# Q weights ahead of the late modulation blocks, and the first attention round inside the last scan step

## The chip, the cores and the metric

One Trainium2 chip. The kernel runs on all 8 cores at once, each with its own 64 of the 512 latent tokens. The metric is the device time of one execution in microseconds (us), which is that of the slowest core. Each core has TensorE (PE in the profile; its weight loads are PEld), VectorE (DVE), ScalarE (ACT), GpSimd (POOL), SyncE (SP, which here issues every DMA from one queue) and 16 DMA engines.

## The reference, cut to what matters

Two layers over 512 latent tokens of 1024 features, with 256 context tokens. Layer 0 mixes with a bidirectional gated DeltaNet (4 heads, chunks, a scan over a state) beside grouped-query attention (8 query heads, 2 key heads), from one input projection; layer 1 mixes with a short gated convolution. Every layer has a gated MLP, and norms whose shift, scale and gate ("modulation") come from a conditioning vector.

```python
mod = jnp.split(s_lat @ mod_w[layer] + mod_b[layer], 6, axis=-1)   # 1024 x 6144 weights for each layer
h = modulate(rms_norm(x, norm_mix_pre[layer]), mod[0], mod[1])
p = h @ w_in                                   # k, v, gates, att k, v | DeltaNet q, gate, att q
o_lat, o_ctx = bidir_deltanet(lat_in, ctx_in)  # two directions, a scan over chunks in each
a_lat = dn_output(o_lat, gate, dn_norm)        # rms_norm(o) * w * silu(gate), per head
s = einsum('bqkgd,bskd->bkgqs', q, k) * HD ** -0.5;  p = softmax(s);  o = einsum('bkgqs,bskd->bqkgd', p, v)
y = concatenate([a_lat, b_lat]) @ w_out
x = x + mod[2] * rms_norm(y, norm_mix_post)
x = x + mod[5] * rms_norm(conv_ffn(modulate(rms_norm(x), mod[3], mod[4])))
```

## The kernel before, in words

Every core computes keys and values for all 768 tokens and everything else for a window of 72 tokens of its own. It is written by hand as one program for each engine, tied together by semaphores; every engine, SP's queue too, works strictly in its written order.

**Projection.** Units 0 to 4 of the input projection (keys, values) are split into two parts and run on all tokens. Units 5 to 10 are the "Q units" (DeltaNet q 5 and 6, gate 7 and 8, attention q 9 and 10), run on the window alone. Each has 1 MB of weights, loaded by `window_unit(u)` into one of the 8 KB slots (`Q_SLOT`). TensorE's loop for them, for each unit: wait for its weights, 64 matmul records of two halves (L531, L532), `first_rows(u + 1)` (8 matmuls, L675), `key_products(u + 1)` (8 matmuls, L702). `key_products(k)` waits until VectorE has done `coupled(k - 2)` (L1559), for its PSUM bank. The second tile of unit 7 waits until VectorE has done the convolution of unit 6, `conv(U_Q + 1)`.

**Modulation.** Five of the ten vectors needed later are made of 40 blocks of 512 KB (`mod_load`): ScalarE scales a block (`mod_product`, L1204), GpSimd adds it up (`mod_sum`, L2003), and `mod_load(i)` waits until the sum of block i - 4 is made. `mod_columns(q)` (L571) then turns a sum into columns on TensorE; the fourth and fifth come after unit 10 and end with the semaphore mod_done at 5. The other 40 blocks (numbers 40 to 79, `pe_load`, L447) go straight to TensorE (`mod_block`, L561, 8 matmuls for a block) through seven buffers. Blocks 40 to 44 are used right behind `mod_columns`, then `key_products(11)`, then blocks 45 to 47, and only then the first product of the scan's set-up. ScalarE's `mod_rows_kept(MOD_EARLY)` (L1197) waits for block 47, and its squares, its last gathers of diagonal blocks (L1245) and the norms' roots stand behind it.

**Elimination.** Meanwhile VectorE inverts 32 x 32 blocks in 31 steps of two operations (L1631, L1634). `coupled(8)` stands behind step 18, `coupled(9)` behind step 23.

**Scan.** Six steps, each with two directions. `in_scan(s, part)` places blocks 48 to 79 in steps 1 to 4. In the last step (s = 5) nothing of a next chunk is prepared.

**Attention.** Two rounds. `att_scores` (L914), `largest` (L1770), `max_turned` (L925), `row_max` (L1775), `max_rows` (L933), `lowered` (L1781, L1786), exponentials (L1323), `att_out` (L950: sums, then values), `reciprocal_sums` (L1794), `attended` (L1800). `values_turned` (L901) turns V, which ScalarE copies to `Vt` (L1309). `delta_out` (L1888, L1891, L1895) is the gated norm of the DeltaNet output.

**The rest.** From `out_units` on, TensorE works through 96 weight units (output projection, MLP 0, short convolution, MLP 1), which `unit(u)` loads into a ring of 17 slots; the first slots come free one after another during the scan and the attention.

## Time and profile before

| | |
|---|---|
| time, median of 3 runs | 721.78 us (719.96 to 721.87) |
| the profiled execution, its own time | 715.65 us |
| its spans, first to last instruction | 699.0 to 713.2 us over the cores; core 3 the slowest, core 0 has 712.9 us |
| busy on the profile's page | TensorE 77%, VectorE 43%, ScalarE 33%, GpSimd 21% |
| DMA | 158.87 MB, mean 223 GB/s |

The span counts from a core's first instruction to its last; the time of the execution is 2.45 us more than the longest span. A share of busy time is a mean over stages that have different limits, so what the change is worth is read in its two stages, 170 to 285 us and 385 to 430 us, from who waits for whom. Times below are from the start of the core's own span.

### The profile page before, as it was taken

To read this page: it belongs to the slowest core of one execution; us is meant where nothing else is said; L and a number is where in the kernel's file an instruction comes from. 1 tells how busy PE (TensorE), PEld (TensorE's weight loads), DVE (VectorE), ACT (ScalarE), POOL (GpSimd) and SP (SyncE) were. 2 spreads that over 40 slices of the span, in tenths; PEclk is the share of its full clock that TensorE was granted. 3 is DMA by queue.
4 is the path that set the end of the run, shared out by engine and by line. 5 is a ranking of instruction groups with operands and counts; after the bars stand their busy time and mean duration, and the time that the engine had idled before them with its cause. 6 is when DMAs were issued, how large, how long until landed. Compare 5 with 4: busy or idle time off the path is not lost.

```text
span 712.9 us, 19878 instructions; the slowest of 8 cores (699.0 to 713.2 us)
## 1 busy us (share of the span) xinstructions
PE 548.9 (77%) x8980; PEld 490.8 (69%) x8980; DVE 303.5 (43%) x733; ACT 234.0 (33%) x496; POOL 146.7 (21%) x94
## 2 busy tenths in 40 slices
PE   1439969899965496898999967778776676687796
PEld 0117759898865375787888857778766675687786
DVE  0439445064489968975644462312200311222201
ACT  2315385885684661101112233211101210321112
POOL 1100034726643642135532200000000000000000
PEclk9968998699987786889999969889989899889999
DMA  8961736446618890043662599998999999788830
GB/s 241 337 203 45 198 127 207 119 177 196 233 60 311 250 314 30 1 136 125 215 237 85 194 321 335 331 352 312 294 322 341 342 341 323 286 266 278 279 131 19
DMA packets 30468, 158.87 MB, mean 223 GB/s; under 512 B 3760, under 2 KB 4528, under 8 KB 19504
## 3 DMA queue, kind: packets, MB, share of 16 engines
q1 hardware_dynamic: 30384, 157.61, 66.6%
q8 instruction: 70, 1.15, 0.7%
q14 instruction: 14, 0.11, 0.1%
HBM read 157.30 MB, written 0.29 MB: 221 GB/s over the span
## 4 chain that ended last, share of the span: by engine, by line
PE 55%; DVE 16%; issue 10%; DMA 8%; ACT 7%; SPq 3%; POOL 1%; DVEq 0%; POOLq 0%
PE ps L531 17%; PE ps L532 15%; DMA w_raw<-in_hyb 7%; DVE blocks_inv L1634 3%; DVE sub_prod L1631 3%; PE ps L561 3%; PE ps L820 2%; PE ps L675 2%; PE ps L843 2%; ACT blocks L1245 1%; PE ps L822 1%; PE ps L571 1%; PE ps L538 1%; PE ps L539 1%; PE ps L540 1%
## 5 line engine op out<-in xcount | busy, mean ns | idle before, releaser
L531 PE MATMUL ps<-h_win,ring 128*64 128x72 f32 x1792 | 133.0, 242 | 20.9 <-issue 14.9
L531 PEld LDWEIGHTS ps<-h_win,ring 128*64 128x64 f32 x1792 | 130.0, 152 | 23.6 <-issue 23.6
L532 PE MATMUL ps<-h_win,ring 128*64 128x72 f32 x1792 | 133.1, 242 | 16.4 <-issue 16.4
L532 PEld LDWEIGHTS ps<-h_win,ring 128*64 128x64 f32 x1792 | 129.9, 152 | 17.1 <-issue 17.1
L2003 POOL TENSOR_TENSOR mod_acc<-mod_acc,mod_blk 128x1024 f32<-128x1024 f32 x35 | 83.0, 2373 | 138.5 <-ACT mod_blk L1204 135.3
L532 PE MATMUL ps<-mid,ring 128*64 128x72 f32 x704 | 50.5, 234 | 11.8 <-issue 11.8
L532 PEld LDWEIGHTS ps<-mid,ring 128*64 128x64 f32 x704 | 48.8, 144 | 9.3 <-issue 9.3
L531 PEld LDWEIGHTS ps<-mid,ring 128*64 128x64 f32 x704 | 48.7, 144 | 7.3 <-issue 7.3
L531 PE MATMUL ps<-mid,ring 128*64 128x72 f32 x704 | 50.4, 234 | 3.8 <-issue 3.8
L1458 DVE SCALAR_TENSOR_TENSOR gate<-ps,vec,gate 128x71 f32<-128x71 f32 x88 | 21.6, 287 | 66.3 <-ACT gate L1368 65.5
L1204 ACT ACTIVATE mod_blk<-mod_blk,cvec 128x1024 f32<-128x1024 f32 x35 | 38.9, 1139 | 15.0 <-DMA mod_blk<-in_mod_w 15.0
L1917 DVE RECIPROCAL rstd_post<-rstd_post 128x72 f32<-128x72 f32 x4 | 2.4, 602 | 93.2 <-ACT rstd_post L1347 93.2
L1634 DVE TENSOR_TENSOR blocks_inv<-blocks_inv,sub_prod 128x31 f32<-128x31 f32 (+15 forms) x62 | 38.3, 618 | 2.1
L1368 ACT ACTIVATE gate<-ps,vec 128x72 f32<-128x72 f32 x44 | 11.7, 316 | 81.1 <-PE ps L532 81.1
L1339 ACT ACTIVATE squares<-ps 128x72 f32<-128x72 f32 x32 | 7.4, 230 | 93.2 <-PE ps L532 93.2
L1631 DVE TENSOR_TENSOR sub_prod<-blocks_inv,blocksT 128x31 f32<-128x31 f32 (+15 forms) x62 | 33.6, 542 | 0.9
L592 PE MATMUL ps<-mod_raw_a,cvec 128*32 128x512 f32 x64 | 13.1, 944 | 21.6 <-DMA mod_raw_a<-in_mod_w 21.6
L2023 POOL TENSOR_TENSOR dn_xt<-blocksT,const 128x512 f32<-128x512 f32 x12 | 18.3, 1533 | 52.7 <-DVE blocksT L1639 28.4
L675 PE MATMUL ps<-const,dn_small 128*128 128x128 f32 x176 | 25.9, 294 | 4.1 <-DVE S L1704 2.2
L531 PE MATMUL ps<-h_window,q_raw 128*64 128x72 f32 x192 | 16.9, 256 | 14.6 <-DMA q_raw<-in_hyb 10.4
L538 PE MATMUL ps<-h_hi,w_hi 128*128 128x512 f32 x64 | 26.5, 415 | 1.7 <-DVE conv_right L1474 1.7
L531 PEld LDWEIGHTS ps<-h_window,q_raw 128*64 128x64 f32 x192 | 15.6, 163 | 15.9 <-DMA q_raw<-in_hyb 10.7
(298 smaller groups left out, 1337.5 us busy)
## 6 DMA issues: line engine op xcount, KB each, us to landing
ring<-in_up SPq DMA_DIRECT2D x44, 1024.0 KB, 11.5
ring<-in_down SPq DMA_DIRECT2D x32, 704.0 KB, 6.0
mod_blk<-in_mod_w SPq DMA_DIRECT2D x40, 512.0 KB, 6.4
pe_blk<-in_mod_w SPq DMA_DIRECT2D x40, 512.0 KB, 6.1
ring<-in_sc_in SPq DMA_DIRECT2D x12, 1024.0 KB, 11.1
mod_raw_a<-in_mod_w SPq DMA_DIRECT2D x8, 1024.0 KB, 25.6
q_raw<-in_hyb SPq DMA_DIRECT2D x6, 1024.0 KB, 10.1
w_raw<-in_hyb SPq DMA_DIRECT2D x5, 1024.0 KB, 8.8
```

What stands on the lines that cost most here:

```text
L531: mm(dst[0:H64], w[:, 0:H64], x, start=start, stop=stop)
L532: return mm(dst[H64:P], w[:, H64:P], x, start=start, stop=stop)
L538: mm(dst, hi, xh[:, k, :], start=k == 0, stop=False)
L561: n = mm(mod_bank[B32 * j:B32 * (j + 1)], cvec[:, k, :], pe_blk[pe_place(i)][:, MW * j:MW * (j + 1)], start=k == 0, stop=k == KC - 1)
L675: i = mm(bank(b, P, h * P), smallv[:, 0, n, 4 * d + h:4 * d + h + 1].to_broadcast([P, P]), C(C_TRI + d), start=True, stop=True)
L820: i = mm(bank(4 + d, P, h * P), vT[:, h, chunk(k)], C(C_NEG), start=True, stop=k < 2)
L1204: nc.scalar.activation((mod_place(i) if k else mod_acc[q % 2])[:, :], mod_place(i)[:, :], ACT.Copy, scale=cvec[:, k, 0:1]).then_inc(sem("m ...
L1458: return V.scalar_tensor_tensor(out=dst, in0=src, scalar=w, in1=dst, op0=ALU.mult, op1=ALU.add)
L1631: V.tensor_tensor(p, x[:, 0:j + 1, j:j + 1].to_broadcast(shape), f[:, j, j + 1:B32].unsqueeze(1).to_broadcast(shape), ALU.mult).then_inc(s ...
L1634: V.tensor_tensor(x[:, 0:j + 1, j + 1:B32], x[:, 0:j + 1, j + 1:B32], p, ALU.subtract).then_inc(sem("elim"), 1)
L2003: G.tensor_tensor(mod_acc[q % 2][:, :], mod_acc[q % 2][:, :], mod_place(i)[:, :], ALU.add).then_inc(sem("mod_sum"), 1)
L2023: G.tensor_tensor(dst[:, :, :].rearrange("p h (q j) -> p h q j", j=B32), a, mask, ALU.mult).then_inc(sem("ex"), 1)
```

## The change

1. SP's order for the Q weights. Before: unit 6, modulation blocks 28 to 33, units 7, 8, 9, blocks 34 to 39, unit 10. After: units 6 and 7, blocks 28 to 31, unit 8, blocks 32 and 33, unit 9, blocks 34 and 35, unit 10, blocks 36 to 39.
2. The last two of the seven buffers of `pe_load` lie where the modulation sums lay, not in slot 0. Blocks 45 and 46, the first in them, now wait for mod_done at 5, before for the end of unit 9.
3. The ring's slots are taken in another order. Unit 0 (1 MB) is issued ahead of block 47, unit 1 behind block 55, the others in the former place; units 2 and 3 wait for the last modulation block, unit 4 for the scan's last inverse, unit 5 for the DeltaNet output.
4. V is turned ahead of the scan (into other PSUM banks, into the place of `av`), and copied by ScalarE behind its last roots.
5. In the last scan step: `att_scores(0)` where V was turned, `max_turned(0)` where the scores were, `max_rows(0)` ahead of the last output product. VectorE has `largest(0)`, `row_max(0)` and `lowered(0)` inside the step. ScalarE has the first exponentials ahead of the squares. `att_scores(1)` stands ahead of the sums of squares.
6. `delta_out` is cut in two: the reciprocal (`delta_scaled`) behind `lowered(1)`, the 8 other operations behind `reciprocal_sums(1)`.

```diff
-          enumerate([x_at + 4 * K, x_at + 8 * K, slot_at[2], slot_at[4], slot_at[4] + 4 * K, slot_at[0], slot_at[0] + 4 * K])]
+          enumerate([x_at + 4 * K, x_at + 8 * K, slot_at[2], slot_at[4], slot_at[4] + 4 * K, R + 34 * K, R + 42 * K])]
...
                 elif i == MOD_PE + 5:
-                    sp.wait_ge(sem("tile"), 2 * (U_SPLIT + 5))
+                    sp.wait_ge(sem("mod_done"), MOD_EARLY)
...
-            for u in range(U_SPLIT + 1, U_G):
+            for u in range(U_SPLIT + 1, U_G + 1):
                 window_unit(u)
-            for i in range(28, 34):
+            for i in range(28, 32):
                 mod_load(i)
-            for u in range(U_G, U_WOUT - 1):
-                window_unit(u)
-            for i in range(34, MOD_PE):
+            window_unit(U_G + 1)
+            for i in range(32, 34):
+                mod_load(i)
+            window_unit(U_AQ)
+            for i in range(34, 36):
                 mod_load(i)
             window_unit(U_WOUT - 1)
+            for i in range(36, MOD_PE):
+                mod_load(i)
...
                 if u == 0:
+                    sp.wait_ge(sem("tile"), 2 * (U_AQ + 1))
+                if u == 1:
+                    sp.wait_ge(sem("Z"), z_count(1, 0, 1))
+                if u == 2:
                     sp.wait_ge(sem("mod_used"), N_MOD - MOD_PE)
-                if u == 1:
+                if u == 4:
                     sp.wait_ge(sem("XF"), 2 * NT)
-                if u == 4:
+                if u == 5:
                     sp.wait_ge(sem("oe"), 2)
...
-            for i in range(MOD_PE + 7, N_MOD):
+            unit(0)
+            for i in range(MOD_PE + len(pe_blk), MOD_PE + 2 * KC):
                 pe_load(i)
-            for u in range(B_UNITS):
+            unit(1)
+            for i in range(MOD_PE + 2 * KC, N_MOD):
+                pe_load(i)
+            for u in range(2, B_UNITS):
                 unit(u)
...
                 for d in range(2):
                     residual(k + d)
                 if not more:
-                    values_turned()
+                    att_scores(0)
                 scores(k)
...
                     mod_columns(len(MOD_VECS) - 1)
-                    att_scores(0)
+                    for g in range(A_KV):
+                        max_turned(0, g)
...
                 if not more:
                     for g in range(A_KV):
-                        max_turned(0, g)
+                        max_rows(0, g)
                 outputs(k + 1)
...
-            for g in range(A_KV):
-                max_rows(0, g)
+            att_scores(1)
             for h in range(HEADS):
                 pe.wait_ge(sem("osq"), h + 1)
...
+            for g in range(A_KV):
+                exponentials(0, g)
             act.wait_ge(sem("oe"), 2)
             for h in range(HEADS):
                 nc.scalar.activation(tmp[h][:, 0:NQ], oT[:, h, :], ACT.Square).then_inc(sem("osq"), 1)
-            for g in range(A_KV):
-                exponentials(0, g)
...
-            delta_out()
-            for g in range(A_KV):
                 largest(1, g)
             reciprocal_sums(0)
             for g in range(A_KV):
                 row_max(1, g)
             for g in range(A_KV):
                 lowered(1, g)
+            delta_scaled()
             attended(0)
             reciprocal_sums(1)
+            delta_out()
             attended(1)
```

## Rows read from the trace of the kernel before

**Rows 1.** Spans and granted TensorE clock of the cores.
```profile
core 0: 712.9 us, clock 0.888
...
core 3: 713.2 us, clock 0.892
```

**Rows 2.** Waits, core 3, 196 to 262 us: total, times, longest.
```profile
PE ps L531 <- DMA q_raw<-in_hyb: 14.2, 2, 11.9
...
PE ps L702 <- DVE dn_l L1559: 5.2, 1, 5.2
```

**Rows 3.** Timeline of TensorE, core 3: start, length, instruction, idle before it.
```profile
239.72 2.08 PE L702 MATMUL ps<-kT 128*128 128x128 f32 x8 [5.17 <-DVE dn_l L1559]
244.11 0.38 PE L531 MATMUL ps<-h_window,q_raw 128*64 128x72 f32 x1 [2.31 <-DMA q_raw<-in_hyb]
...
249.14 4.60 PE L571 MATMUL ps<-const,mod_acc 128*128 128x1 f32 x32
253.66 4.49 PE L561 MATMUL ps<-pe_blk,cvec 128*32 128x256 f32 x40
...
259.32 1.50 PE L561 MATMUL ps<-pe_blk,cvec 128*32 128x256 f32 x24
```

**Rows 4.** Timeline of TensorE, core 0.
```profile
245.65 2.07 PE L702 MATMUL ps<-kT 128*128 128x128 f32 x8 [9.79 <-DVE dn_l L1559]
...
251.37 3.63 PE L571 MATMUL ps<-const,mod_acc 128*128 128x1 f32 x32
...
259.95 1.50 PE L561 MATMUL ps<-pe_blk,cvec 128*32 128x256 f32 x24
```

**Rows 5.** Timeline of VectorE, core 3: the elimination ahead of coupled(8).
```profile
228.23 0.42 DVE L1634 TENSOR_TENSOR blocks_inv<-blocks_inv,sub_prod 128x255 f32<-128x255 f32 x1
228.69 2.47 DVE L1631 TENSOR_TENSOR sub_prod<-blocks_inv,blocksT 128x252 f32<-128x252 f32 x1
```

**Rows 6.** Timeline of SP, core 3: DMA issues.
```profile
234.26 4.57 SPq L447 DMA_DIRECT2D pe_blk<-in_mod_w  x7
```

**Rows 7.** Timeline of ScalarE and VectorE, core 3, behind block 47.
```profile
260.89 0.38 ACT L1197 ACTIVATE mod_rows<-ps 128x256 f32<-128x256 f32 x1 [6.90 <-PE ps L561]
...
266.75 1.25 DVE L1619 STREAM_TRANSPOSE blocksT<-blocks 128x1024 f32<-128x1024 f32 x1 [4.34 <-ACT blocks L1245]
```

**Rows 8.** One 512 KB block issued alone at 160.40 us, core 3.
```profile
DMA to landing us min/median/max: 3.7/3.7/3.7
```

**Rows 9.** Three stretches of core 3; the last two figures are DMA share and GB/s.
```profile
171.20:176.70 5.50, 5.50 (x49) 5.50 (x48) 5.10 (x13) 2.08 (x3) 4.82 (x2) 1.00 1.00 382
...
245.00:257.70 12.70, 12.70 (x134) 10.28 (x131) 10.55 (x29) 6.22 (x15) 2.54 (x2) 0.63 0.87 290
...
257.70:269.10 11.40, 7.37 (x100) 5.65 (x92) 3.59 (x10) 6.99 (x16) 5.95 (x6) 0.80 0.88 328
```

**Rows 10.** Timeline of TensorE, core 4: block 47 there.
```profile
249.99 0.64 PE L561 MATMUL ps<-pe_blk,cvec 128*32 128x256 f32 x8 [2.33 <-DMA pe_blk<-in_mod_w]
```

**Rows 11.** The last scan step and the attention, core 3: timeline of TensorE and VectorE.
```profile
407.50 3.25 PE L914 MATMUL ps<-aq,ak 64*128 64x144 f32 x24 [1.03 <-DVE PT L1786]
...
410.32 1.95 DVE L1888 RECIPROCAL head_rstd<-head_rstd 128x288 f32<-128x288 f32 x1 [2.87 <-ACT head_rstd L1331]
410.68 2.32 PE L950 MATMUL ps<-PT,const 128*64 128x144 f32 x24
...
416.73 0.68 DVE L1775 TENSOR_REDUCE max_of_row<-ps 72x2 f32<-72x256 f32 x2
...
421.73 3.15 PE L950 MATMUL ps<-PT,const 128*64 128x144 f32 x24 [3.48 <-ACT PT L1323]
...
424.63 2.16 PE L950 MATMUL ps<-PT,Vt 128*64 128x144 f32 x24
...
424.92 1.06 DVE L1794 RECIPROCAL rden<-ps 128x144 f32<-128x144 f32 x1 [4.03 <-PE ps L950]
...
426.83 0.31 DVE L1800 TENSOR_TENSOR mix<-ps,rden 128x144 f32<-128x144 f32 x1 [0.86 <-PE ps L950]
```

More of the change, by code:

```diff
@@ L170, in hybrid_trunk @@
         cosT, sinT = region("cosT", SEQ, 58), region("sinT", SEQ, 60)
-        oT = view(place("oT", HEADS * NQ, F32, slot_at[1]), "p (h t) -> p h t", t=NQ)
+        oT = view(region("oT", HEADS * NQ, 33.25), "p (h t) -> p h t", t=NQ)
         S = [view(region(f"S{d}", HEADS * P, 65 + 2 * d), "p (h t) -> p h t", t=P) for d in range(2)]
@@ L208, in hybrid_trunk @@
         ring = [place(f"ring{i}", KC * UW, F32, a0) for i, a0 in
[L209 to L210 removed]
+                enumerate([slot_at[i] for i in (0, 1, 2, 4, 3, 5)] + [R + K * a for a in (0, 8, 16, 24, 56, 64, 72, 80)]
+                          + [R + K * a for a in (32, 40, 48)])]
         mix = view(place("mix", KC * NQ, F32, x_at), "p (c t) -> p c t", t=NQ)
@@ L479, in _ @@
                 mod_load(i)
-            for u in range(U_SPLIT + 1, U_G):
+            for u in range(U_SPLIT + 1, U_G + 1):
                 window_unit(u)
-            for i in range(28, 34):
+            for i in range(28, 32):
                 mod_load(i)
-            for u in range(U_G, U_WOUT - 1):
-                window_unit(u)
-            for i in range(34, MOD_PE):
+            window_unit(U_G + 1)
[3 more added lines that the diff above has]
+            for i in range(34, 36):
                 mod_load(i)
             window_unit(U_WOUT - 1)
-            for i in range(MOD_PE, MOD_PE + 7):
+            for i in range(36, MOD_PE):
+                mod_load(i)
+            for i in range(MOD_PE, MOD_PE + len(pe_blk)):
                 pe_load(i)
@@ L513, in unit @@
                        else A["up1"][u - B_UP1] if u < B_DOWN1 else A["down1"][u - B_DOWN1])
-                sp.dma_start(ring[u % RING][:, 0:src.shape[1]], src).then_inc(sem(f"load{u % RING}"), 16)
-            for i in range(MOD_PE + 7, N_MOD):
+                sp.dma_start(ring[u % RING][:, 0:src.shape[1]], src).then_inc(sem(f"load{ring_sem(u)}"), 16)
+            unit(0)
+            for i in range(MOD_PE + len(pe_blk), MOD_PE + 2 * KC):
                 pe_load(i)
-            for u in range(B_UNITS):
+            unit(1)
+            for i in range(MOD_PE + 2 * KC, N_MOD):
+                pe_load(i)
+            for u in range(2, B_UNITS):
                 unit(u)
@@ L811, in residual @@
                 d = k % 2
+                if k == 0:
+                    pe.wait_ge(sem("Va"), 1)
                 if k >= 2:
@@ L880, in _, with values_turned @@
             pe.wait_ge(sem("ev_a"), 2 * HEADS)
+            def values_turned():
+                pe.wait_ge(sem("M"), 2 * NT)
+                for n in range(NT):
+                    i = tr(bank(4 + n // 4, P, P * (n % 4)), av[:, n * P:(n + 1) * P], ident)
+                i.then_inc(sem("Vatr"), 1)
             for d in range(2):
@@ L896, in _ @@
             late_norm_rows(3)
-            def values_turned():
-                pe.wait_ge(sem("XF"), 2 * NT)
-                for n in range(NT):
-                    i = tr(bank(2 + n // 4, P, P * (n % 4)), av[:, n * P:(n + 1) * P], ident)
-                i.then_inc(sem("Vatr"), 1)
             def att_scores(r):
@@ L1005, in _ @@
             i.then_inc(sem("Vatr"), 1)
-            att_scores(1)
             att_out(0)
@@ L1014, in unit_in @@
             def unit_in(u):
-                pe.wait_ge(sem(f"load{u % RING}"), 16 * (EARLIER[u % RING] + u // RING + 1))
+                n = ring_sem(u)
+                pe.wait_ge(sem(f"load{n}"), 16 * (EARLIER[n] + u // RING + 1))
             def wcol(u, k, r):
@@ L1807, in _ @@
                 intra(k)
+                if not more:
+                    for g in range(A_KV):
+                        largest(0, g)
                 eliminate_more(1)
@@ L1816, in _ @@
                 V.tensor_tensor(vnb[1][:, :, :], pbank(5), per(6, CHUNK_ORDER[1][s], 1), ALU.mult).then_inc(sem("vn1"), 1)
+                if not more:
+                    for g in range(A_KV):
+                        row_max(0, g)
                 intra(k + 1)
@@ L1826, in _ @@
                     rope(s - 1)
-                if not more:
-                    for g in range(A_KV):
-                        largest(0, g)
                 out_part(k)
@@ L1838, in _ @@
                     late_normed(6)
+                if not more:
+                    for g in range(A_KV):
+                        lowered(0, g)
                 out_part(k + 1)
@@ L1882, in late_norm_weights, with delta_scaled @@
                 post_weights(3, 1, 5, V_FFNPOST + KC).then_inc(sem("norm_w"), 1)
-            def delta_out():
+            def delta_scaled():
                 dve.wait_ge(sem("ev_a"), 2 * HEADS + 1)
@@ L1888, in delta_out @@
                 V.reciprocal(onorm[:, :], onorm[:, :]).then_inc(sem("orc"), 1)
+            def delta_out():
                 dve.wait_ge(sem("orc"), 1)
@@ L1897, in _ @@
             for g in range(A_KV):
-                row_max(0, g)
-            for g in range(A_KV):
-                lowered(0, g)
-            delta_out()
-            for g in range(A_KV):
                 largest(1, g)
```

17 lines of the change are left out of this document (8 added, 9 removed).

## Prediction

> **What bounds the kernel now.** I read first the spans of all cores [rows 1]: cores 0 and 3 end together, 0.3 us apart, so what the change does to each of them counts. Then I read the waits of TensorE in the stretch of the Q units. On core 3 it waited 14.2 us for Q weights, 11.9 of them ahead of unit 7, and 5.2 us for VectorE's `coupled(8)` [rows 2]. The timeline shows what the last of these waits are worth: key_products(10) ended at 241.80, and unit 10 began at 244.11, 2.31 us later, when its weights came [rows 3]. On core 0 the same unit began with no wait for weights: there key_products(10) had waited 9.79 us for VectorE and ended at 247.72 [rows 4]. So the Q weights set this stage on one kind of core and VectorE on the other. Of the eight cores I count three (3, 5, 6) of the first kind.
>
> The instant that all later work hangs on I call M: the end of the fourth and fifth `mod_columns`. It is 253.74 on core 3 (249.14 + 4.60) and 255.00 on core 0 (251.37 + 3.63) [rows 3, 4]. Block 47 is used up at 260.82 and 261.45 [rows 3, 4], that is M + 7.1 and M + 6.5. ScalarE then wakes from a wait of 6.90 us for just this block, and VectorE waits 4.34 us more for ScalarE's gathers behind it [rows 7]. Whatever delays block 47 delays the scan. The end of the attention is the second place [rows 11]. From 426 us on TensorE never waits for a weight unit (none stands in its waits), so where ring units are loaded is worth nothing by itself.
>
> **The Q weights, step by step.** The 11.9 us ahead of unit 7 are not to be had: its second tile needs the convolution of unit 6, which VectorE makes behind elimination step 9 at about 221 us, and unit 7 ended at 224.2. Then key_products(10) needs `coupled(8)`. VectorE is never idle in the elimination, and its operations take 2.47 us instead of 0.42 each time GpSimd adds a block [rows 5]. The sum of blocks is the same after the change and comes a little earlier, so `coupled(8)` comes no earlier; one more slow operation ahead of it costs 2.05 us. What is left on core 3 is the wait of 2.31 us, and a better clock: on core 0, with no such wait, `mod_columns` took 3.63 us instead of 4.60, and unit 10 took 2.8 instead of 4.1. That is 4.6 us at most and nothing at least; I take the middle, M 2.4 us earlier on core 3. On core 0 I take 0.
>
> **What is made late.** Before, SP issued blocks 40 to 46 in one go from 234.26 [rows 6], long before M, and block 47 as soon as block 40 was used, 1.1 us behind M. After, block 45 waits for M itself. Behind it in SP's queue stand block 46, cos and sin (256 KB each), ring unit 0 (1 MB), and then block 47: 0.5 + 0.5 + 0.25 + 0.25 + 1 + 0.5 MB, 3.15 million bytes. A block issued alone lands after 3.7 us [rows 8]; at 382 GB/s its 524,288 bytes are 1.4 us, which leaves 2.3 us before the bytes flow. Blocks 45 and 46 are thus there at about M + 5 and hardly late, since 40 to 44 and key_products(11) take TensorE to M + 5.6 (259.32 less 253.74) [rows 3]. Block 47 is late. The stretches of full load moved 382, 290 and 328 GB/s [rows 9]; the nearest in place is the second, the next is the third. The bytes take 8.2 us, 10.8 us or 9.6 us, so block 47 lands at M + 10.5, + 13.1 or + 11.9; I take the last. With 0.6 us for its matmuls it is used at M + 12.5, against M + 7.1 and M + 6.5: 5.4 us later on core 3 (4.0 to 6.6), 6.0 on core 0 (4.6 to 7.2).
>
> The landing order was nearly that of issue in this queue. The Trainium skill (DMA: Bandwidth & Descriptors, "Bandwidth") has about 358 GB/s for a core whose neighbour on the same HBM streams too; by that the block would land at M + 11.1, 0.8 us sooner than by my row, inside its bounds.
>
> TensorE idles some 6 us ahead of block 47, and what follows runs at the lower of its two clock levels. Core 4 has a small case of it, a wait of 2.33 us for block 47 [rows 10]. From its block 47 (250.6) to its first scan product (273.4) it took 22.8 us, core 3 21.9. I add 0.9 us (0 to 0.9).
>
> Turning V ahead of the scan costs nothing: six transposes (0.8 us) fall into TensorE's 4 us of waiting for VectorE at 265.5 to 269.5 us, and ScalarE's copy (0.8 us) into its idle time up to 284. Without that cover it would be 1.6 us. Unit 1 behind block 55 delays block 56 by 2.5 us; that lands then at about 317 and is used at 332. The new wait of block 45 has behind it every later DMA, and of these only block 47 is due soon.
>
> **The attention.** In the last step `att_scores(0)` moves up by 4.7 us, VectorE's maxima fill its gaps, and the second `lowered(0)` ends at about 404.9 instead of 407.4. The DeltaNet output comes 1.7 us later (405.2 for 403.5), because VectorE lowers first. The squares, their sums and the root follow, so that the root is ready at 409.3 instead of 410.2, and `att_out(0)`, which waits for it, starts at 409.4 instead of 410.68: 1.3 us earlier. Now the gain: before, VectorE made the reciprocal of 1.95 us and the rest of `delta_out` ahead of `largest(1)`, and `row_max(1)` came at 416.73 [rows 11]. After, `largest(1)` is done while `att_out(0)` runs; `max_turned(1)` follows `att_out(0)` at 413.1, and `row_max(1)` starts at 413.6, 3.1 us earlier. The chain from there to `att_out(1)` is as before (5.0 us, 416.73 to 421.73), so that starts at 418.6. It takes 3.15 us for the sums and ends 5.06 us behind its start: 423.7. Behind the sums VectorE has now 1.06 us of reciprocal and the 8 operations of `delta_out` (1.6 us, 412.31 to 413.91) ahead of `attended(1)`, more than TensorE's second half covers, 2.16 us [rows 11]. The output projection thus starts at 424.5 instead of 426.5, and no longer waits 0.2 us inside for `attended(1)`: a gain of 2.2 us. It is 0.9 if `att_scores(1)` runs at the low clock (3.25 us as now, 1.7 taken) and holds up the sums of squares, and 3.7 if `att_out(1)` runs at the high one until VectorE bounds.
>
> **Sum.** Core 3: + 5.4 + 0.9 - 2.4 - 2.2 = + 1.7 us, 714.9. Core 0: + 6.0 + 0.9 - 0 - 2.2 = + 4.7, 717.6. The profiled execution would be 4.4 us longer at its slowest core (717.6 for 713.2). In other executions a core of either kind can be the last, so I take the mean of 1.7 and 4.4, + 3.0 us. Its own time was 715.65, the median of the runs shown 721.78, which is 6.1 us above; I add the difference to the median: 724.8 us. The rest of the kernel is taken as unchanged: at its start five ring units are outstanding both before and after.
>
> **Rivals.** (a) Faster: M moves on every core. If `coupled(8)` comes earlier, because fewer adds stand ahead of it, and the clock stays high, M is 4.6 us earlier, and block 47 at 382 GB/s costs 4.0: - 4.6 + 4.0 - 2.2 = - 2.8 us, 719.0. It decides once M gains 2 us or more on cores of both kinds at that rate. For it: 9.8 us of waiting on core 0. Against: VectorE has no idle time there. (b) No change: block 47 passes unit 0. The Trainium skill (DMA: Bandwidth & Descriptors, "Queues, rings and completion order") has completion out of the order of issue. As a mechanism here: cos, issued behind block 46, landed 0.8 us ahead of it at 254.3. If all of unit 0 is passed, block 47 lands 2.7 us sooner, M + 9.2: core 3 - 1.0, core 0 + 2.0, mean + 0.5: 722.3. Against it: 0.8 us is all that this row shows for 256 KB. (c) Slower still: 290 GB/s and the tail's lower gain: + 7.2 + 0.9 - 0.9 = + 7.2 us on core 0: 729.0. (d) The Q order does nothing, since VectorE bounds, and the rest is as forecast: core 3 is + 4.1, like core 0: 726.2; this lies within my forecast.
>
> **Chances.** Forecast, (d) with it, 0.45; (a) 0.20; (b) 0.20; (c) 0.15. The measurement tells 0.3% (2.2 us) from no change. Faster takes (a) and a little of (b): 0.22. Slower takes (c) and most of the forecast: 0.53. Same: 0.25. The range of 8 in 10 goes from 718.5, which holds (a), to 729, (c). The forecast's own range is 722.5 to 727.5.
>
> **What the profile after would show.** Block 45 issued at M, block 47 landed 10 to 13 us behind it, TensorE waiting 5 us or more for it, ScalarE's L1197 later by as much. Unit 10 directly behind key_products(10) on all cores, which still wait for `coupled(8)`. `row_max(1)` some 25 us behind the last `residual` instead of 28, and `delta_out` ahead of `attended(1)`. I am wrong if block 47 lands by M + 8, if M comes 4 us earlier on all cores, or if the tail gains more than 4 us.

## Result, and the profile after

The changed kernel took 725.6 us (median of 5 executions, 724.51 to 739.41), the kernel before 719.96 us (718.66 to 721.87) beside it. The ratio is 1.0074, 95% interval [1.0044, 1.0105]: 5.3 us slower. One of the five (739.41) had one die disturbed and is left out of the ratio. The forecast was 724.8 us, 3.0 us slower; in later runs on another chip the same kernel was 4.5 us slower (below, the second set). The profiled execution took 727.75 us. These are spans and clocks of some of its cores; core 6 is the slowest and the one that the page shows [rows 1 for before].

```profile
core 0: 712.0 us, clock 0.866
...
core 6: 726.0 us, clock 0.854
```

The waits of TensorE from 196 to 270 us (total, times, longest), on core 6:

```profile
PE ps L545 <- DVE qT L1474: 15.0, 2, 10.8
PE ps L575 <- DMA pe_blk<-in_mod_w: 8.9, 3, 5.6
PE ps L716 <- DVE dn_l L1575: 5.0, 1, 5.0
```

and on core 0, in the same stretch:

```profile
PE ps L545 <- DVE qT L1474: 14.5, 2, 11.1
...
PE ps L575 <- DMA pe_blk<-in_mod_w: 4.8, 1, 4.8
```

No wait for `q_raw` is left [rows 2]. Its 14.2 us have become a wait for VectorE's `qT` (15.0 us on core 6, where core 3 waited 2.0 us for `qT` before), as the forecast had it. New are the waits for `pe_blk`. The timeline of TensorE on core 6 (start, length, instruction, idle before it) shows M, the end of the fourth and fifth `mod_columns`, at 248.28 + 3.63 = 251.91, and then block 45, block 46 and block 47 one by one, each behind a wait of its own:

```profile
248.28 3.63 PE L585 MATMUL ps<-const,mod_acc 128*128 128x1 f32 x32
251.85 3.46 PE L575 MATMUL ps<-pe_blk,cvec 128*32 128x256 f32 x40
...
258.19 0.64 PE L575 MATMUL ps<-pe_blk,cvec 128*32 128x256 f32 x8 [1.27 <-DMA pe_blk<-in_mod_w]
...
260.86 1.08 PE L575 MATMUL ps<-pe_blk,cvec 128*32 128x256 f32 x8 [2.03 <-DMA pe_blk<-in_mod_w]
...
267.58 1.08 PE L575 MATMUL ps<-pe_blk,cvec 128*32 128x256 f32 x8 [5.63 <-DMA pe_blk<-in_mod_w]
```

Block 47 is used up at 268.7, M + 16.7. On core 0 M is 243.7, blocks 45 and 46 came in time, and block 47 is used up at M + 11.7:

```profile
240.02 3.63 PE L585 MATMUL ps<-const,mod_acc 128*128 128x1 f32 x32
...
248.60 1.07 PE L575 MATMUL ps<-pe_blk,cvec 128*32 128x256 f32 x16
...
254.44 0.97 PE L575 MATMUL ps<-pe_blk,cvec 128*32 128x256 f32 x8 [4.76 <-DMA pe_blk<-in_mod_w]
```

The other engines pay with it [rows 7]: on core 6 ScalarE now waits 12.18 us where it waited 6.90, and VectorE 4.80 us behind ScalarE's gathers.

```profile
268.73 0.38 ACT L1214 ACTIVATE mod_rows<-ps 128x256 f32<-128x256 f32 x1 [12.18 <-PE ps L575]
```

```profile
275.83 1.25 DVE L1635 STREAM_TRANSPOSE blocksT<-blocks 128x1024 f32<-128x1024 f32 x1 [4.80 <-ACT blocks L1262]
```

Why the two cores differ stands in SP's queue and in the windows. SP's issues on core 6, and then on core 0 (start, time of the group, what):

```profile
251.95 1.06 SPq L450 DMA_DIRECT2D pe_blk<-in_mod_w  x2
253.06 0.42 SPq L500 DMA_DIRECT2D cosT<-in_cos  x1
253.53 1.47 SPq L501 DMA_DIRECT2D sinT<-in_sin  x1
255.04 2.01 SPq L524 DMA_DIRECT2D ring<-in_w_out  x1
257.10 5.24 SPq L450 DMA_DIRECT2D pe_blk<-in_mod_w  x7
```

```profile
243.69 0.81 SPq L450 DMA_DIRECT2D pe_blk<-in_mod_w  x2
...
245.49 0.44 SPq L524 DMA_DIRECT2D ring<-in_w_out  x1
245.97 9.80 SPq L450 DMA_DIRECT2D pe_blk<-in_mod_w  x8
```

Block 47 was issued 2.3 us behind M on core 0 and 5.2 us behind it on core 6, where the descriptors of sin and of unit 0 took SP 1.47 and 2.01 us instead of 0.4. In stretches of 2.5 us and more from M on, the last two figures are DMA share and GB/s, core 6 first:

```profile
251.95:254.45 2.50, 2.50 (x36) 1.40 (x39) 2.33 (x10) 2.42 (x8) 0.00 (x0) 0.70 0.19 15
254.45:256.95 2.50, 2.47 (x16) 1.50 (x8) 2.36 (x7) 2.06 (x4) 0.00 (x0) 0.61 0.90 247
...
259.45:261.95 2.50, 1.08 (x8) 0.20 (x8) 0.26 (x1) 0.00 (x0) 2.50 (x2) 0.57 1.08 329
261.95:267.54 5.59, 0.00 (x0) 0.00 (x0) 0.00 (x0) 0.00 (x0) 4.20 (x5) 0.50 0.98 298
```

```profile
243.69:246.19 2.50, 2.50 (x32) 1.31 (x35) 2.29 (x10) 2.41 (x9) 0.00 (x0) 0.64 0.63 154
246.19:248.69 2.50, 2.50 (x24) 1.49 (x20) 2.36 (x8) 2.40 (x4) 0.00 (x0) 0.68 1.00 390
248.69:251.19 2.50, 0.98 (x16) 0.33 (x16) 2.50 (x5) 0.00 (x0) 1.40 (x1) 1.00 1.07 439
```

Core 0 gets up to 439 GB/s, core 6 at most 329. The cores fall into two groups of four: on 0, 2, 5 and 7 M is 243.7 to 247.9 and block 47 lands at M + 10.7 to 11.3; on 1, 3, 4 and 6 M is 250.5 to 252.8 and it lands at M + 13.3 to 15.6. In each of the pairs 0 and 1, 2 and 3, 4 and 5, 6 and 7 one core is early and one late. The Trainium skill (HBM Reference, "Specifications (TRN2)") has two cores of a pair share their memory's bandwidth, about 425 GB/s for one that streams alone and 358 for each of two. The 439 GB/s of the early core are 3% above the first figure, in a stretch of 2.5 us whose DMA share reads 1.07, so the rate is read a little high. The 247 to 329 of the late one lie below its share, and no run here changed only the neighbour, so this cause is argued and not shown.

**The attention.** On core 0 it went as forecast, and further: the second round's scores, the sums and `att_out(0)` run at the high level of the clock, and `row_max(1)` (L1791) starts 23.4 us behind the last step's first `residual` (387.4), where it was 28.2 us [rows 11].

```profile
403.79 1.74 PE L931 MATMUL ps<-aq,ak 64*128 64x144 f32 x24 [0.69 <-DVE PT L1802]
...
407.26 1.69 PE L967 MATMUL ps<-PT,const 128*64 128x144 f32 x24 [0.69 <-ACT head_rstd L1347]
...
410.80 0.75 DVE L1791 TENSOR_REDUCE max_of_row<-ps 72x2 f32<-72x256 f32 x2 [0.75 <-PE ps L942]
...
414.73 1.94 DVE L1910 RECIPROCAL head_rstd<-head_rstd 128x288 f32<-128x288 f32 x1
...
416.98 3.15 PE L967 MATMUL ps<-PT,const 128*64 128x144 f32 x24 [4.59 <-DVE mix L1816]
```

The last two lines hold a place that the forecast missed: `att_out(1)` waits for `attended(0)` (the mix, L1816), and that now stands behind the reciprocal of 1.94 us. It starts 6.2 us behind `row_max(1)` and not 5.0. On core 6 the granted clock is at its low level (0.50) from 413.4 to 420.2; two matmuls of `outputs` (L875) take 0.64 us there and 0.39 before it, and the second scores 2.94 for 1.74:

```profile
412.46 0.39 PE L875 MATMUL ps<-dn_qg,S 128*128 128x72 f32 x2
...
414.17 0.64 PE L875 MATMUL ps<-dn_qg,S 128*128 128x72 f32 x2
...
417.72 2.94 PE L931 MATMUL ps<-aq,ak 64*128 64x144 f32 x24
```

From the last step's first `residual` to the output projection it is 38.0 to 38.4 us on all cores before, and after 35.4 us on the four early cores, 37.9 on cores 1, 4 and 6, and 40.7 on core 3.

The table is read from the timelines of all eight cores of the one profiled execution of each kernel (means, us): M; from M until block 47 is used up; from M to the first `residual`; from there to the first `residual` of the last step; from there to the output projection; from there to the end. The last column is the measured ratio to the kernel before, of the same chip.

```
                            M   block47  first res  last res  outproj   end    ratio
before                  249.5     6.9      29.2      107.1     38.1   282.5     1
changed                 248.9    14.0      36.6      108.2     37.0   285.7   1.0074
e5_changed_again        248.0    14.3      37.1      108.5     37.2   280.9   1.0063
e7_two_blocks_ahead     249.0    17.6      40.2      108.7     36.9   282.7   1.0107
e1_unit0_last           247.6    10.8      33.2      108.2     36.9   282.3   1.0023
e6_cos_sin_early        247.0     8.7      30.9      108.3     39.6   281.8   1.0012
e2_blocks_as_before     248.0     6.5      29.7      108.1     38.2   279.6   0.9993
e4_attention_alone      249.0     7.2      29.4      108.7     37.0   281.4   0.9988
e3_q_order_alone        248.3     6.6      29.7      108.3     38.3   284.3   1.0021
e9_second_gap_alone     248.9     6.8      29.4      107.4     36.3   291.4   1.0031
e12_first_gap_alone     248.6     6.4      29.4      107.1     37.0   285.0   0.9971
e8_gaps_filled          247.6     6.9      29.6      108.1     35.2   284.0   0.9943
e11_filled_delta_earlier 249.2    6.7      29.2      106.8     34.2   288.9   0.9964
e10_before_filled       252.1     7.0      28.9      107.1     38.6   286.5   1.0045
```

### The profile page after: what moved, and what is told of

Its sections match the earlier page's. It is cut to its first block, busy times and chain, and to the rows that moved or that the text cites. A ratio compares the mean times of both kernels' runs of the same rounds, so it can differ in the third digit from the quotient of the medians.

```text
span 726.0 us, 19880 instructions; the slowest of 8 cores (706.3 to 726.0 us)
## 1 busy us (share of the span) xinstructions
PE 568.0 (78%) x8980; PEld 508.0 (70%) x8980; DVE 302.6 (42%) x733; ACT 233.8 (32%) x496; POOL 146.5 (20%) x94
## 4 chain that ended last, share of the span: by engine, by line
PE 59%; DVE 13%; issue 9%; DMA 8%; ACT 6%; SPq 3%; POOL 1%; DVEq 0%; POOLq 0%
PE ps L546 18%; PE ps L545 16%; DMA w_raw<-in_hyb 7%; DVE sub_prod L1647 3%; DVE blocks_inv L1650 3%; PE ps L575 2%; PE ps L552 2%; PE ps L689 2%; PE ps L553 2%; PE ps L554 2%; PE ps L836 2%; PE ps L859 2%; DMA pe_blk<-in_mod_w 1%; PE ps L585 1%; PE ps L838 1%
## 5 line engine op out<-in xcount | busy, mean ns | idle before, releaser
L545 PE MATMUL ps<-h_win,ring 128*64 128x72 f32 x1792 | 137.9, 248 | 19.1 <-issue 13.2
L545 PEld LDWEIGHTS ps<-h_win,ring 128*64 128x64 f32 x1792 | 134.7, 157 | 21.6 <-issue 21.5
L546 PE MATMUL ps<-h_win,ring 128*64 128x72 f32 x1792 | 138.1, 248 | 14.4 <-issue 14.3
L546 PEld LDWEIGHTS ps<-h_win,ring 128*64 128x64 f32 x1792 | 134.6, 157 | 15.4 <-issue 15.4
L545 PE MATMUL ps<-mid,ring 128*64 128x72 f32 x704 | 55.7, 248 | 7.4 <-issue 7.4
L546 PEld LDWEIGHTS ps<-mid,ring 128*64 128x64 f32 x704 | 54.0, 157 | 9.7 <-issue 9.7
L546 PE MATMUL ps<-mid,ring 128*64 128x72 f32 x704 | 55.8, 248 | 5.7 <-issue 5.7
L545 PEld LDWEIGHTS ps<-mid,ring 128*64 128x64 f32 x704 | 53.8, 157 | 4.3 <-issue 4.3
L1474 DVE SCALAR_TENSOR_TENSOR gate<-ps,vec,gate 128x71 f32<-128x71 f32 x88 | 21.6, 287 | 71.6 <-ACT gate L1384 70.8
L1384 ACT ACTIVATE gate<-ps,vec 128x72 f32<-128x72 f32 x44 | 11.7, 317 | 82.0 <-PE ps L546 82.0
L1650 DVE TENSOR_TENSOR blocks_inv<-blocks_inv,sub_prod 128x31 f32<-128x31 f32 (+15 forms) x62 | 36.3, 585 | 2.1
L575 PE MATMUL ps<-pe_blk,cvec 128*32 128x256 f32 x320 | 23.4, 413 | 8.9 <-DMA pe_blk<-in_mod_w 8.9
L689 PEld LDWEIGHTS ps<-const,dn_small 128*128 128x128 f32 x176 | 23.5, 206 | 5.2 <-DVE S L1720 2.4
## 6 DMA issues: line engine op xcount, KB each, us to landing
ring<-in_up SPq DMA_DIRECT2D x44, 1024.0 KB, 11.1
```

What stands on the lines that cost most here:

```text
L545: mm(dst[0:H64], w[:, 0:H64], x, start=start, stop=stop)
L546: return mm(dst[H64:P], w[:, H64:P], x, start=start, stop=stop)
L575: n = mm(mod_bank[B32 * j:B32 * (j + 1)], cvec[:, k, :], pe_blk[pe_place(i)][:, MW * j:MW * (j + 1)], start=k == 0, stop=k == KC - 1)
L689: i = mm(bank(b, P, h * P), smallv[:, 0, n, 4 * d + h:4 * d + h + 1].to_broadcast([P, P]), C(C_TRI + d), start=True, stop=True)
L1474: return V.scalar_tensor_tensor(out=dst, in0=src, scalar=w, in1=dst, op0=ALU.mult, op1=ALU.add)
L1650: V.tensor_tensor(x[:, 0:j + 1, j + 1:B32], x[:, 0:j + 1, j + 1:B32], p, ALU.subtract).then_inc(sem("elim"), 1)
```

## Experiments

**First set: one part alone, or one part undone.** The kernel before took 715.85 us on this chip (median of 35 executions).

`e1_unit0_last`, from the changed kernel:

```
-            unit(0)
-            for i in range(MOD_PE + len(pe_blk), MOD_PE + 2 * KC):
-                pe_load(i)
-            unit(1)
-            for i in range(MOD_PE + 2 * KC, N_MOD):
+            for i in range(MOD_PE + len(pe_blk), N_MOD):
                 pe_load(i)
-            for u in range(2, B_UNITS):
+            for u in range(B_UNITS):
                 unit(u)
```

> The changed kernel, with ring units 0 and 1 issued behind the last modulation block instead of ahead of blocks 47 and 56; blocks 45 and 46 still wait for M. Theory 1 (what stands ahead of block 47 in SP's queue is the loss): the 1 MB of unit 0 is gone from in front of block 47, which took 3.1 us in the changed kernel where the queue ran at its full rate (sin landed at 250.06 us, unit 0 at 253.14 on core 0) and more on the cores whose M comes late. Block 47 is used 8.5 to 9 us behind M on the cores with an early M (11.7 to 12.4 in the changed kernel) and 11 to 13 on the others (14.5 to 16.7). The time comes down by 3 to 4 us, to 1.5 to 2.5 us above the kernel before. Theory 2 (the loss is a lower granted clock in the output and feed-forward stages, which has nothing to do with the order of the loads): block 47 comes earlier as above but the time stays 4 us or more above the kernel before, with mean clocks again near 0.87 where the kernel before has 0.89.

Measured: 717.3 us, ratio 1.0023 [0.9992, 1.0053]. Block 47 is used at M + 9.4 to 9.8 on four cores and M + 10.6 to 12.8 on the others. On core 0 its wait is 1.97 us instead of 4.76:

```profile
252.95 0.64 PE L571 MATMUL ps<-pe_blk,cvec 128*32 128x256 f32 x8 [1.97 <-DMA pe_blk<-in_mod_w]
```

Unit 1, which this edit moves too, was issued behind block 47 in any case. So the megabyte of unit 0 is worth 3.2 us of block 47's delay, and, against the changed kernel's two ratios, 0.40 to 0.51% or 2.9 to 3.7 us of time. The clock alone (theory 2) is out: its mean over the executions was 0.877, that of the kernel before 0.878.

`e2_blocks_as_before`, from e1: the last two places of `pe_blk` at `slot_at[0]` again,

```
-                    sp.wait_ge(sem("mod_done"), MOD_EARLY)
+                    sp.wait_ge(sem("tile"), 2 * (U_SPLIT + 5))
...
                 if u == 0:
-                    sp.wait_ge(sem("tile"), 2 * (U_AQ + 1))
+                    sp.wait_ge(sem("mod_used"), N_MOD - MOD_PE)
```

> The changed kernel, with everything about the late modulation blocks as before: blocks 45 and 46 in the Q weights' slot and issued with 40 to 44, ring units behind the last block. The new order of the Q weights, V turned ahead of the scan and the attention round inside the last step stay. Theory 1: block 47 is used 6.5 to 7.5 us behind M on all cores, M is at most 253 us, and the time is 2 to 4 us below the kernel before (2.5 from the attention, 0 to 1.5 from the Q order). Theory 2 (lower clock, whatever the loads do): 0 to 3 us above the kernel before. If the attention part gains only where M is early (35.4 us from the last residual to the output projection on four cores of the changed kernel, 37.9 or more on the other four), the time is within 1 us of the kernel before or a little below.

Measured: 714.8 us, ratio 0.9993 [0.9969, 1.0017]. Block 47 is used at M + 6.5. With it all of the loss is gone, but only the loss: the 2 to 4 us of gain that I expected are not there. Seven of the eight cores took 37.9 us or more in the attention and one 35.4.

`e3_q_order_alone`: the kernel before with the `window_unit` and `mod_load` lines of the change.

> The kernel before, with the new order of Q weight units and modulation blocks 28 to 39 alone. Theory 1: unit 7 and unit 10 no longer wait for weights; M comes 1 to 3 us earlier on the cores whose M was 253 to 255 us, for the rest VectorE's coupled(8) bounds, and the time is 0 to 2 us below the kernel before. Rival (the Q order costs, because the blocks that it puts back are late for GpSimd's sums and so for the cores that had an early M): M 2 us or more later on the cores where it was 243 to 246 us, and no gain in the time.

Measured: 715.5 us, ratio 1.0021 [0.999, 1.0053]. The latest M is 251.9 (255.0 before), and no wait for `q_raw` stands among the waits. In the mean over the cores M is 1.2 us earlier, and the output projection 0.7 us later (424.6 for 423.9), since M to it takes 1.9 us longer. Of that 1.2 us lie between the first and the last `residual`: there four cores of the kernel before took 19.5 or 19.6 us to the second step, at a granted clock of 0.92 or 0.93, and four 21.5 to 21.9, at 0.81 or 0.82; here it is two and six. The Q order moves M and gains no time that can be measured.

`e4_attention_alone`: e2 with the order of Q units and blocks 28 to 39 of the kernel before.

> The changed kernel with the order of all loads as before (Q weights, modulation blocks, ring units), so only V turned ahead of the scan and the attention round inside the last step remain. Theory 1: 35.4 to 35.9 us from the last residual to the output projection instead of 38.1, the scan as before, and the time 2 to 2.7 us below the kernel before. Rival (TensorE, busier in the last step, gets the low clock for it): 37.5 us or more from the last residual to the output projection on half of the cores or more, and the time within 1 us of the kernel before.

Measured: 714.04 us, ratio 0.9988 [0.9955, 1.002]. Three cores took 35.4 us in the attention, five 37.9: my figure for all cores came out on three, and the rival's 37.9 on five. The time, 0.9 us lower, is the rival's too. M to the first `residual` is 29.4 us (29.2 before), so turning V ahead of the scan shows no cost beyond 0.2 us; e3, which does not turn it there, has 29.7.

**Second set: the dose of block 47's delay, and the clock.** The kernel before took 718.28 us here (17 executions). `e5_changed_again` is the changed kernel, unedited.

> The changed kernel once more, unedited, as the measure for the other kernels of this call. Theory 1 (the late block 47 is the loss): again 4 to 6 us above the kernel before, and the mean clock over its executions within 0.005 of that of the kernel before. Theory 2 (the clock in the output and feed-forward stages is part of the loss): the mean clock again 0.007 or more below, and 3 us or more of the difference behind the start of the output projection.

Measured: 723.05 us, ratio 1.0063 [1.0043, 1.0082]; the mean clock 0.862, of the kernel before 0.865. The output projection is 6.9 us late, as in the first profile (6.8), and the rest took 280.9 us where the first profile had 285.7 and the kernel before 282.5. So nothing shows the 3 us behind the output projection in the first profile to be an effect of the change; I take them as scatter.

`e6_cos_sin_early`: e1, with the issue of cos and sin (and their wait) moved between block 44 and block 45.

> The changed kernel with ring units 0 and 1 behind the last modulation block (as in e1_unit0_last) and with cos and sin issued ahead of block 45's wait instead of behind block 46. Theory 1: block 47 then has only blocks 45 and 46 ahead of it. It is used 8.3 to 9.5 us behind M in the mean over the cores, where e1 had 10.8, and the time comes down by 1.3 us against e1, to 0 to 1 us above the kernel before. Rival (0.5 MB of many small rows is nothing beside the blocks, or the rest of e1's delay is the wait of block 45 itself): 10.3 us or more and the time of e1, 1.5 us above the kernel before.

Measured: 718.1 us, ratio 1.0012 [0.999, 1.0034]; block 47 is used at M + 8.7, 2.1 us sooner than in e1, and on core 0 it waits 0.67 us:

```profile
250.77 0.91 PE L573 MATMUL ps<-pe_blk,cvec 128*32 128x256 f32 x8 [0.67 <-DMA pe_blk<-in_mod_w]
```

The place is as theory 1 had it. The time against e1 (0.11% less) is inside both intervals. In the two profiled executions the output projection starts at the same time (425.9 and 425.8 us), because the attention of e6 took 39.6 us there and that of e1 36.9.

`e7_two_blocks_ahead`, from the changed kernel:

```
-            for i in range(MOD_PE + len(pe_blk), MOD_PE + 2 * KC):
+            for i in (48, 49, 47, *range(50, MOD_PE + 2 * KC)):
```

> The changed kernel with blocks 48 and 49 issued ahead of block 47, so that 1 MB more stands in front of it. Theory 1: block 47 is used 3 us later than in the changed kernel (17 us behind M in the mean over the cores instead of 14.0), the scan starts that much later and the time is 3 us above that of the changed kernel, 8 us above the kernel before. Rival (only the first microseconds of the delay count, since VectorE and ScalarE have work until then, or the bytes of one queue overlap): less than 1 us above the changed kernel.

Measured: 726.46 us, ratio 1.0107 [1.0088, 1.0127], 0.44% or 3.2 us above the changed kernel of this set. Block 47 is used at M + 17.6; on core 0 TensorE waits 8.49 us for it:

```profile
262.64 1.08 PE L575 MATMUL ps<-pe_blk,cvec 128*32 128x256 f32 x8 [8.49 <-DMA pe_blk<-in_mod_w]
```

The five kernels e2, e6, e1, changed and e7 form a row: block 47 at M + 6.5, 8.7, 10.8, 14.3, 17.6, and the ratio 0.9993, 1.0012, 1.0023, 1.0063, 1.0107. 11.1 us of delay cost 1.14%, 8.2 us: 0.7 us of time for each. The output projection moves nearly as far as the block, from 424.0 us in e2 to 434.8 in e7; why a part of that does not show in the time was not found. A rival in which only the first microseconds count has nothing for it.

**Third set: why the attention gains so little.** Here a helper is added whose results nothing reads:

```
+            def fill(b, n):
+                for _ in range(n):
+                    mm(bank(b, NQ, 6 * NQ), ones, ident[:, 0:NQ], start=True, stop=True)
...
                     for g in range(A_KV):
                         max_turned(0, g)
+                    fill(0, 3)
...
+            fill(4, 15)
             att_out(1)
```

`e8_gaps_filled` (e2 with both; run in the second set):

> e2_blocks_as_before with idle time of TensorE in the attention filled by matmuls whose result nothing reads: 3 ahead of the first outputs of the last scan step (a gap of 1.1 us) and 15 ahead of the second att_out (a gap of 4.6 us). Theory 1 (the lower clock level comes behind these gaps, and it is what takes the attention's gain away on most cores): outputs, the scores of the second round and att_out(0) stay at the high level on all cores, att_out(1)'s sums take 1.7 us instead of 3.15, 34 to 35.4 us from the last residual to the output projection on all cores instead of 37.9 on most, and the time 2 to 4 us below e2. Rival (the level falls wherever TensorE has worked long, gap or not): 37.9 us or more on half of the cores, and the time of e2 or above it.

Measured: 714.77 us, ratio 0.9943 [0.9923, 0.9964], 4.1 us below the kernel before. The attention takes 35.6 us on six cores and 33.9 to 34.0 on two. Core 0:

```profile
399.77 0.79 PE L919 MATMUL ps<-const 128*128 128x72 f32 x6
...
406.35 3.13 PE L931 MATMUL ps<-aq,ak 64*128 64x144 f32 x24 [0.69 <-DVE PT L1804]
...
416.40 3.51 PE L919 MATMUL ps<-const 128*128 128x72 f32 x30
421.16 1.69 PE L967 MATMUL ps<-PT,const 128*64 128x144 f32 x24 [1.24 <-DVE mix L1818]
```

The second filling does what was expected (1.69 us for 3.15). The first does not keep the level on six cores: it falls all the same, but 3.4 us later, and it comes back at the same place. Behind the last step's first `residual` (379.7 us in e2, 389.9 in e8, both core 0) the low stretch goes from 13.2 to 20.0 us in e2 and from 16.6 to 20.0 in e8. So it still catches the second scores (3.13 us) and no longer `outputs`. These rows (stretch, busy times; the third figure from the end is the granted clock) are of e2 and then of e8:

```profile
393.70:395.70 2.00, 2.00 (x11) 2.00 (x11) 1.93 (x6) 0.80 (x1) 0.00 (x0) 0.50 0.00 0
```

```profile
403.90:405.90 2.00, 1.75 (x16) 1.61 (x15) 1.97 (x5) 0.92 (x1) 0.00 (x0) 1.00 0.00 0
...
407.90:409.90 2.00, 2.00 (x16) 1.72 (x15) 0.40 (x1) 1.26 (x1) 0.00 (x0) 0.50 0.56 160
```

My theory of the first gap has the mechanism wrong. The times fit what I expected: by the two ratios e8 is 0.5% or 3.6 us below e2.

The next three ran on a chip where the kernel before took 721.6 us (27 executions). `e9_second_gap_alone` is e8 without `fill(0, 3)`.

> e8_gaps_filled without the 3 matmuls ahead of outputs: only the 15 ahead of the second att_out stay. Theory 1 (most of e8's gain is att_out(1) at the high level, 1.69 us for its sums instead of 3.15, until VectorE bounds 1.2 us behind it): 36.4 us or less from the last residual to the output projection on the cores whose outputs run at the low level (37.9 in e2), 34 us on the others, and the time 1 to 3 us below e2. Rival (the first gap is what matters, since the level falls behind it): 37.9 us stays, and the time is that of e2.

Measured: 724.41 us, ratio 1.0031 [1.0, 1.0062]. The attention is as expected on seven cores, 36.4 us on six and 34.0 on one; the eighth took 38.1. The mean is 1.9 us less than that of e2. The time is not as expected: 0.3% above the kernel before, where e2 was 0.1% below it. From the output projection to the feed-forward part it took 21.4 us (18.1 in e2). From there to the end it took 270.0 us where e2's profile had 261.5, but e2 ran on another chip: e10 and e11, on the chip of e9, took 267.2 and 267.3 us there, so most of that difference goes with the chip and not with the fillings.

`e10_before_filled`: the kernel before with `fill(4, 12)` ahead of `att_out(1)`.

> The kernel before, none of the change in it, with 12 matmuls whose result nothing reads ahead of the second att_out, where TensorE waits 3.5 us for the exponentials. Theory 1 (the filled gap gains by itself, with the change or without): the sums of att_out(1) take 1.7 us instead of 3.15, the output projection starts 1.2 to 1.5 us earlier (36.8 us behind the last residual instead of 38.1), and the time is 1 to 1.5 us below the kernel before. Rival (the low level comes 10 us later instead, in the first weight units, and takes it back): the output projection starts earlier and the second stage of the feed-forward part does not; the time is within 0.5 us of the kernel before. If this kernel is as fast as e8, the change's attention part is worth nothing.

Measured: 725.66 us, ratio 1.0045 [1.0016, 1.0074]. Here both theories miss: in place of 36.8 us the attention takes 38.6.

```profile
422.97 4.73 PE L906 MATMUL ps<-const 128*128 128x72 f32 x24
```

The 12 matmuls ran at the low level, took 4.73 us instead of 2.8, and overran the exponentials, which were there at 426.5, by 1.2 us. The sums of `att_out(1)` then took 3.04 us, at the low level in spite of them. The clock fell where it fell in the kernel before, 30.2 us behind the last step's first `residual`, and the filling had begun only 0.6 us ahead of that place. In e8 and e9 the filling begins at 26.5 and 27.3 us on six cores each, and there the level does not fall at 30.2.

`e11_filled_delta_earlier`, from e8:

```
             attended(0)
-            reciprocal_sums(1)
             delta_out()
+            reciprocal_sums(1)
```

> e8_gaps_filled, with the 8 operations of delta_out ahead of the second reciprocal instead of behind it: there VectorE waits 1.87 us for TensorE's sums, and behind the reciprocal they hold up the last attended(1), for which TensorE waits 1.19 us. Theory 1: att_out(1) and VectorE then end together, 34.4 us from the last residual to the output projection on the cores with 35.6 in e8, and the time 1 us below e8, 5 us below the kernel before. Rival (the place is not on the path, or the clock falls so much sooner behind it): as e8.

Measured: 718.51 us, ratio 0.9964 [0.9939, 0.9989]. The attention takes 34.2 us on all eight cores, as expected; the 5 us of gain are 2.6.

`e12_first_gap_alone`: e8 without `fill(4, 15)`; the kernel before took 716.48 us beside it (17 executions).

> The fourth of the set e2 (no gap filled), e9 (the second alone, 36.3 us from the last residual to the output projection in the mean over the cores), e8 (both, 35.2): the 3 matmuls ahead of the first outputs of the last step, none ahead of the second att_out. Theory 1 (the first 3 only move the low level from outputs to att_scores(1), where VectorE's maxima and the root of the sums cover most of it; the second 15 gain in the attention and pay for it in the weight units behind it, 20.7 to 21.6 us from the output projection to the first feed-forward matmul with them and 18.1 without): 36.5 to 37.2 us from the last residual to the output projection, 18 to 18.5 from there to the feed-forward part, and a time 0.2 to 0.6% below the kernel before. Rival (the two fillings only work together, or the times of e8 and e9 differ by the chip's own scatter): 37.9 us, and the time of e2, 0.1% below the kernel before.

Measured: 714.69 us, ratio 0.9971 [0.9946, 0.9995]. 37.0 us on all eight cores, 19.8 us from there to the feed-forward part. Here too the low level has left `outputs` and stays on the second scores (16.6 to 20.0 us behind the `residual`, on all eight cores):

```profile
404.67 2.99 PE L931 MATMUL ps<-aq,ak 64*128 64x144 f32 x24 [0.69 <-DVE PT L1803]
...
419.48 3.15 PE L967 MATMUL ps<-PT,const 128*64 128x144 f32 x24 [4.59 <-DVE mix L1817]
```

Three kernels with the first filling are faster than the kernel before with their whole interval (e8, e11, e12). Their intervals overlap, so which is best stays open, as does why e9 loses. Without a filling, the change's attention on the former loads (e2, e4) equals the kernel before.

## Why the forecast was right in its sign and short in its size

In the first profile the output projection starts 6.8 us later in the mean over the cores. That is made of: M - 0.6, block 47 + 7.1, from block 47 to the first `residual` + 0.3, the scan + 1.1, the attention - 1.1. The forecast had - 1.2, + 5.7, + 0.9, 0 and - 2.2, in all + 3.2 with the two kinds of core in equal number (+ 3.0 on record, where core 0 counts with its 4.4).

**Block 47.** The mechanism was right: it waits in SP's queue behind the blocks 45 and 46, cos, sin and unit 0, and lands 1.2 to 1.7 us behind unit 0 on all eight cores; rival (b), in which it passes unit 0, has no trace for it. (Small loads do pass: on cores 4 and 6 cos landed 1.1 us ahead of block 46, which was issued before it.) The size was right on four cores, M + 10.7 to 11.3 for my bounds of 10.5 and 13.1. It was too small on the four others, 13.3 to 15.6. The step that failed is "I take the last", 328 GB/s with 290 as the low bound, for all cores alike: on core 6 the bytes flowed at 15 GB/s in the first 2.5 us and 247 in the next, and its SP needed 5.2 us, where that of core 0 needed 2.3, until block 47 was issued. Worked out as in the forecast, with 2.3 us before the bytes flow, the four late cores moved their 3.15 million bytes at 237 to 286 GB/s; that is an estimate from their landings. Rival (c) with 290 GB/s and M + 13.1 came nearest to these cores, and its rate was still too high. The step "blocks 45 and 46 are hardly late" also failed there: core 6 waits 1.27 and 2.03 us for them.

**The Q weights.** M moved as the middle of my bounds on the late cores (254.5 to 251.7 in the mean of four), and came 1.5 us later on the early ones (244.5 to 246.0), where I had taken nothing. In e3 neither shows in the time (1.0021, with 1 inside the interval). Rival (a) has M 4.6 us earlier on every core; it is not. Which core of a pair is late changes from one execution to the next (core 0 was late before and early after), so late cores are compared with late ones here. That the 11.9 us of waiting ahead of unit 7 are not to be had was right: the waits went over to `qT`.

**The clock behind the idle.** 0.9 us was too much in the mean: from block 47 to the first `residual` it was 22.3 us before, 22.6 and 22.8 in the two profiles of the changed kernel, with TensorE idle for 4.76 us (core 0) and 5.63 us (core 6) ahead of the block. On the late cores the term was about right, 21.9 us before and 22.6 after. The early ones had 22.8 us already, and the forecast added the term on every core.

**The attention.** The term of - 2.2 us held only where the clock stayed high until `att_out(1)`, and there the gain was 2.7. In the seven kernels with the change's attention and no filling, 21 of 56 cores took 35.4 us (2.7 less than before), 24 took 37.9, and 11 took 39.5 to 42.4; the mean is 37.5, a gain of 0.6 us. I had named the low level as my lower bound, but put it only on the second scores; it can also fall inside `outputs`, on the sums and on `att_out(0)`, and then the path is longer than before. The step "the chain from there to `att_out(1)` is as before (5.0 us)" missed the reciprocal of 1.94 us ahead of `attended(0)`: it was 6.2 us. Moving `attended(0)` ahead of it was not tried.

**The rest** was taken as unchanged: 285.7 and 280.9 us for 282.5, without direction.

So at the output projection the errors were 1.4 us for block 47, 1.1 for the attention, 1.1 for the scan at the low level and 0.6 for the Q weights, all on the slow side, against 0.6 for the idle: from + 3.2 to + 6.8. The term of the scan is the step to its second `residual`, as in e3: two cores took 19.6 us for it, at a granted clock of 0.92, where four did before, and six took 21.6 to 21.9, at 0.81 or 0.82. Of these, 5.3 and 4.5 us are left in the time of the slowest core. The median of 725.6 is closer to the forecast of 724.8 than the difference is, and that is luck: it comes about because the kernel before came out at 719.96 us beside it and not at the 721.78 from which I started.

## What to carry to other kernels

Before a load is put ahead of another in a queue, ask what the later one releases: a megabyte that is needed some 175 us later delayed the work by 3.2 us, and cost 2.9 to 3.7 us of time, because a block that three engines wait for stood behind it. Where cores load at the same time, price the bytes by the slowest stretch of the slowest core. And a gain on a path whose matmuls take either of two lengths should be read on all cores, since the profile of one core shows only one of its outcomes.

## What was not expected of the hardware

- Three matmuls that nothing reads, in a gap of 1.1 us, moved the place where TensorE's granted clock fell by 3.4 us and left the place where it rose (e12, e8), and the three kernels with them are the fast ones (0.9971, 0.9943, 0.9964). What decides where it falls was not found. The 15 in the gap of 4.6 us gave 1.8 to 1.9 us ahead of the output projection and took 0.9 (e8 against e12) to 3.3 us (e9 against e2) between it and the feed-forward part; both pairs ran on different chips. The 12 in the kernel before ran at the low level and did harm (e10).
- In the stretch from the output projection to the feed-forward part, kernels whose `att_out(1)` runs at the high level take 20.7 to 21.6 us in the mean over the cores, the others 18.0 to 19.8. On core 0 the stretch has a granted clock of 0.85 in e8 and of 0.96 in e2. Of the 4.3 us between these two rows TensorE is busy for 2.3; the other 2.0 are idle time, which the clock alone does not explain:

```profile
425.50:447.30 21.80, 13.56 (x322) 12.49 (x322) 4.51 (x20) 7.48 (x26) 0.00 (x0) 0.85 1.01 332
```

```profile
417.60:435.10 17.50, 11.23 (x320) 10.42 (x321) 4.45 (x20) 7.41 (x26) 0.00 (x0) 0.96 1.00 323
```

- One core draws 439 GB/s for 2.5 us, and another, in the same loads of the same program, gets 247 to 329 at a DMA share of 0.90 to 1.08. The cause was not isolated.
